# A hybrid encoder layer on eight cores: the first norm's factor moved behind the projections, and Silu as one function

## The chip, the cores and the metric

The kernel runs as one launch on the 8 cores of a Trainium2 chip. Each core has five engines with a queue of their own: TensorE (matmuls), VectorE, ScalarE, GpSimd and SyncE, which here only issues DMAs. The time is that of the slowest core in device microseconds. The median of three runs is 690.61 us (690.09 to 693.12). Each core computes a stretch of tokens of its own.

## The reference

The layer has a token mixer and a channel mixer, each between two norms. What the change touches is the start of the token mixer:

```python
def rms_norm(x, g):
    xf = x.astype(jnp.float32)
    y = xf * lax.rsqrt(jnp.mean(xf * xf, axis=-1, keepdims=True) + EPS)
    return (y * g.astype(jnp.float32)).astype(x.dtype)
...
h = rms_norm(x, norm_mix_pre)
proj = h @ w_in                       # q, k, v, z, x/B/C, dt_raw
...
xbc = jax.nn.silu(depthwise_conv(xbc, conv_w, conv_b))
dt = jax.nn.softplus(dt_raw + dt_bias)
...
y = (y.reshape(b, l, D_SSD) * jax.nn.silu(z)).astype(z.dtype)
```

The norm's factor, one number per token, multiplies every projection of that token. Eight heads of neighbourhood attention use q, k and v; sixteen heads of a bidirectional state-space scan use x, B, C and the step sizes dt. Their outputs are gated by silu(z), normalised, projected and added to the input, and a gated MLP follows.

## The kernel before, in words

Tokens lie along the free dimension, channels on partitions: x is eight slabs of 128 channels by 1032 columns, in three thirds of 344 columns. The scan's own window of the core has 258 columns. A matmul in full precision is made of three in a rounded format: `three` (L500 to L503) multiplies hi by hi, hi by lo and lo by hi, where hi is the rounded operand and lo what the rounding left. So weights and x are split: ScalarE writes hi (L937 for weights, L954 for x), and GpSimd or VectorE subtracts it to get lo (L1697 or L1268 for weights, L410 for x). Weights come as units of 128 by 1024 (`UNITS`), through a ring of three raw buffers and two split ones; `lo_on_vector` says which units' lo VectorE makes.

The order of the work is written out by hand. `JOBS` lists the projections and turns in the order of TensorE's list, and each job hands its PSUM bank to ScalarE, which reads it (`read_conv`, L998, and others). `before_job` and `after_job` say what ScalarE does around a read. Every engine's queue is a straight list, and semaphores with names join them: `h_full` (x normalised), `h_lo0`/`h_lo1`, `dt_done`, `da_ready`, `cs_done`, `qs_ready`, `conv_done`, `silu_done`, `seg_masked`. An instruction that waits holds all that stands behind it on its engine.

The front, before: ScalarE squares x (L944), VectorE and GpSimd add (L404, L405), TensorE sums over channels (L527), ScalarE takes the root (L922), VectorE the reciprocal (L1277), and then VectorE multiplies x by gain and factor in place (L1280). Then come the split (L954, L410), the step sizes' projection `steps` (L536, L537) and the two B tiles, conv 0 and 1, in thirds. `turned_steps` (L546) turns the step sizes to tokens; VectorE makes softplus and decays of them (L1322 to L1351); TensorE sums them (L577 to L581, the semaphore `cs_done`). They are saved to DRAM (L453, the cst job) and loaded back in the scan's layout by SyncE (`rows_of_sums`, L344), ahead of the weights of later units (L431) on the same queue.

The conv of a tile has five taps: the centre one with the bias on ScalarE (L1006), four on VectorE (L1293). Silu is x/2 times (1 + tanh(x/2)), with the half in the weights of the conv: Tanh on ScalarE (L1012) and one operation on VectorE (L1303 to L1308). In the scan, tile X(j) of eight is convolved and turned while tile j-1 is multiplied: VectorE runs `weighted_others`, `entering`, `passed_on`, `masked`, `y_of` and `masses` (L1464, L1467), ScalarE the Exp of the masked decays (L1017). `FILLS` puts k, q, v and z projections beside it. The z tiles gate the output with the same Tanh (L1116, L1474); attention's Exp is in `probabilities` (L1022). ScalarE holds one table of functions at a time, and an ACT_TABLE_LOAD stands where the next function needs another.

## Time and profile before

| | us |
|---|---|
| median of three runs | 690.61 |
| profiled execution | 690.66 |
| its span (core 0) | 688.9 |
| spans of the eight cores | 681.7 to 688.9 |
| TensorE busy | 611.5 (89%) |
| VectorE busy | 513.3 (75%) |
| ScalarE busy | 294.3 (43%) |
| GpSimd busy | 250.5 (36%) |

The span runs from the first to the last instruction of the slowest core; the profiled execution's own time holds 1.76 us around it. Busy shares are means over stages: the front (to about 123 us), the scan (to about 360 us), attention, and the output and MLP. A wait is read from the row of the instruction that waited, which names in square brackets its idle time and the engine that ended it.

### The profile page before, as it was taken

Reading aid. Unit: us, or ns where it says so; the run is one execution under the profiler, and the core shown is the slowest. Engines: PE = TensorE matmul, PEld = TensorE weight load, DVE = VectorE, ACT = ScalarE, POOL = GpSimd, SP = SyncE. Lnnn points to the kernel's source line nnn. Section 1 sums busy time; section 2 is a strip of 40 time slices with the busy share of each in tenths; the row PEclk is TensorE's granted clock in tenths of the full one; section 3 lists DMA queues with packets and bytes.
Section 4 is the critical chain, followed back from the end, with each engine's and each line's share of the span. In section 5 each row is a group of like instructions: output and inputs, shape, how many; then the busy total and the mean of one; then the engine's idle time right before and its main releaser. Section 6 shows DMA issues by size and latency. Waiting matters only on the chain.

```text
span 688.9 us, 10324 instructions; the slowest of 8 cores (681.7 to 688.9 us)
## 1 busy us (share of the span) xinstructions
PE 611.5 (89%) x3996; PEld 546.3 (79%) x3996; DVE 513.3 (75%) x825; ACT 294.3 (43%) x519; POOL 250.5 (36%) x138
## 2 busy tenths in 40 slices
PE   1499899899997999998878986896889999999994
PEld 0289798799996999998854355896789999999993
DVE  1895965767867669669766666658888888888885
ACT  4533353433333343245345456455444444444433
POOL 2541412511421421413156233104255555555551
PEclk9999999999999999999999996898999999999998
DMA  8500112401113112112224223373345566655541
GB/s 230 178 31 1 61 62 78 119 31 52 62 52 76 37 52 71 43 52 93 91 85 126 74 71 115 98 211 98 122 156 181 178 178 173 184 181 181 183 153 61
DMA packets 29024, 73.75 MB, mean 107 GB/s; under 512 B 2544, under 2 KB 13616, under 8 KB 28976
## 3 DMA queue, kind: packets, MB, share of 16 engines
q1 hardware_dynamic: 25868, 70.96, 34.0%
q10 hardware_dynamic: 3108, 2.13, 1.1%
q8 instruction: 32, 0.52, 0.3%
q14 instruction: 16, 0.13, 0.1%
HBM read 72.00 MB, written 1.08 MB: 106 GB/s over the span
## 4 chain that ended last, share of the span: by engine, by line
PE 47%; DVE 32%; issue 7%; ACT 7%; DMA 4%; POOL 2%; SPq 1%; ACTq 0%; DVEq 0%; POOLq 0%
PE bank L501 11%; PE bank L503 11%; PE bank L502 11%; DVE working L1658 4%; DVE normalised_rounded L1268 4%; ACT normalised_rounded L937 3%; DVE working_rounded L1666 2%; DVE working L1293 2%; DMA weights<-w_proj 2%; DVE inputs L1280 2%; DVE working L1659 2%; PE bank L654 2%; DMA inputs<-x 1%; DVE working L1660 1%; PE bank L678 1%
## 5 line engine op out<-in xcount | busy, mean ns | idle before, releaser
L501 PE MATMUL bank<-normalised_rounded,weights_rounded 128*128 128x344 f32 (+4 forms) x480 | 158.8, 331 | 12.2 <-POOL weights_rounded L1697 5.1
L503 PE MATMUL bank<-normalised_rounded,weights_rounded 128*128 128x344 f32 (+4 forms) x480 | 154.9, 323 | 0.0
L502 PE MATMUL bank<-normalised_rounded,weights_rounded 128*128 128x344 f32 (+4 forms) x480 | 154.8, 323 | 0.0
L1697 POOL TENSOR_TENSOR normalised_rounded<-normalised,normalised_rounded 128x1024 fp32r<-128x1024 f32 (+1 forms) x45 | 106.7, 2374 | 108.5 <-ACT normalised_rounded L937 108.5
L1697 POOL TENSOR_TENSOR weights_rounded<-weights,weights_rounded 128x1024 fp32r<-128x1024 f32 x27 | 68.2, 2527 | 123.2 <-ACT weights_rounded L937 123.2
L501 PEld LDWEIGHTS bank<-normalised_rounded,weights_rounded 128*128 128x128 f32 x480 | 93.2, 194 | 17.4 <-issue 6.3
L501 PE MATMUL bank<-inputs_rounded,normalised_rounded 128*128 128x258 f32 (+1 forms) x336 | 97.2, 289 | 1.7 <-POOL normalised_rounded L1697 1.5
L937 ACT CAST normalised_rounded<-normalised 128x1024 fp32r<-128x1024 f32 (+1 forms) x82 | 81.8, 1003 | 38.9 <-PE bank L503 38.0
L502 PEld LDWEIGHTS bank<-normalised_rounded,weights_rounded 128*128 128x128 f32 x480 | 93.4, 194 | 2.8
L503 PEld LDWEIGHTS bank<-normalised_rounded,weights_rounded 128*128 128x128 f32 x480 | 93.1, 194 | 2.7
L503 PE MATMUL bank<-inputs_rounded,normalised_rounded 128*128 128x258 f32 (+1 forms) x336 | 94.5, 281 | 0.0
L502 PE MATMUL bank<-inputs_rounded,normalised_rounded 128*128 128x258 f32 (+1 forms) x336 | 94.4, 281 | 0.0
L1293 DVE SCALAR_TENSOR_TENSOR working<-working 128x684 f32<-128x684 f32 (+2 forms) x88 | 81.2, 923 | 7.2 <-ACT working L1006 4.8
L501 PEld LDWEIGHTS bank<-inputs_rounded,normalised_rounded 128*128 128x128 f32 x336 | 63.2, 188 | 6.6 <-POOL normalised_rounded L1697 5.3
L502 PEld LDWEIGHTS bank<-inputs_rounded,normalised_rounded 128*128 128x128 f32 x336 | 63.6, 189 | 0.8
L503 PEld LDWEIGHTS bank<-inputs_rounded,normalised_rounded 128*128 128x128 f32 x336 | 63.4, 189 | 0.0
L1666 DVE TENSOR_TENSOR working_rounded<-working,working_rounded 128x256 fp32r<-128x256 f32 x22 | 49.2, 2239 | 15.9 <-ACT working_rounded L1238 15.9
L1268 DVE TENSOR_TENSOR normalised_rounded<-normalised,normalised_rounded 128x1024 fp32r<-128x1024 f32 (+1 forms) x37 | 45.3, 1225 | 15.5 <-ACT normalised_rounded L937 15.5
L998 ACT COPY working<-bank 128x344 f32<-128x344 f32 (+1 forms) x32 | 14.1, 440 | 83.3 <-PE bank L503 83.3
L1704 POOL TENSOR_TENSOR working<-working 86x1032 f32<-86x1032 f32 x8 | 15.7, 1964 | 92.4 <-DMA working<-sums_by_head 84.0
L1232 ACT ACTIVATE working<-working 128x256 f32<-128x256 f32 x22 | 9.2, 419 | 81.8 <-DVE working L1660 81.8
L1658 DVE TENSOR_SCALAR working<-working 128x256 f32<-128x256 f32 x22 | 38.9, 1767 | 0.8
(232 smaller groups left out, 1200.8 us busy)
## 6 DMA issues: line engine op xcount, KB each, us to landing
normalised<-w_gu SPq DMA_DIRECT2D x44, 512.0 KB, 4.6
weights<-w_proj SPq DMA_DIRECT2D x32, 512.0 KB, 3.5
normalised<-w_down_rows SPq DMA_DIRECT2D x22, 512.0 KB, 3.5
normalised<-w_out_tiles SPq DMA_DIRECT2D x16, 384.0 KB, 4.1
inputs<-x SPq DMA_DIRECT2D x6, 688.0 KB, 12.4
working<-bias SPq DMA_DIRECT2D x16, 240.0 KB
working<-sums_by_head ACTq DMA_DIRECT2D x6, 346.7 KB
inputs<-x SPq DMA_DIRECT2D x1, 1032.0 KB, 6.1
```

Source lines behind the costliest of these rows:

```text
L501: mm(out, hi_w, hi, start=first, stop=False)
L502: mm(out, hi_w, lo, start=False, stop=False)
L503: return mm(out, lo_w, hi, start=False, stop=last)
L654: m = mm(banks[6][:, i // 2 * P:i // 2 * P + P], at(BTOK + (NCH + i) * 256 + g * P, P), at(XWO + i * P, P), start=i % 2 == 0, stop=i % 2 == 1)
L937: copy(unit_hi(u), unit_raw(u)).then_inc(S["hi_split"], 1)
L998: m = copy(at(RAW[t % 2] + at0, width), turning(n)[:, 0:width])
L1268: tt(unit_lo(u), unit_raw(u), unit_hi(u).bitcast(F), ALU.subtract).then_inc(S["lo_vector"], 1)
L1293: m = stt(acc, at(RAW[t % 2] + o + i, wide), col("conv_w", 5 * t + i), acc, ALU.mult, ALU.add)
L1658: chained(ts(acc, normed[:, 0:OWN], col("fconv_w", 3 * p), col("fconv_b", p), ALU.mult, ALU.add))
L1666: tt(at_r(F_LO + p % 2 * OWN, OWN), act_, at_r(F_HI + p % 2 * OWN, OWN).bitcast(F), ALU.subtract).then_inc(S["f_lo"], 1)
L1697: tt(unit_lo(u), unit_raw(u), unit_hi(u).bitcast(F), ALU.subtract).then_inc(S["lo_pool"], 1)
L1704: tt(seg, seg, spread(of_pair(QSJ, j)[0:CH], CH), ALU.subtract).then_inc(S["seg_ready"], 1)
```

## The change

x reaches the core as six contiguous pieces, a half of the slabs by a third of the columns, so a row of a DMA is 5504 bytes where it was 1376. The first weights are loaded ahead of x. Projections take x times the norm's gain; the factor RSTD is kept in a place of its own and multiplied in later: on the conv tiles' raw projections (`scale`), on the step sizes (`inverse`), on k (`scale_keys`), on z (`scale_z`), on q in `query_block`, and on v through nine small matmuls that turn RSTD to keys (RK), and ScalarE's scale operand. GpSimd no longer makes lo of x; VectorE makes all of it and the lo of conv 1's weights. Silu is one function on ScalarE, and 25 table loads stand where 8 stood, because Silu and Exp are in different tables.

```diff
 # SyncE
-            sp.dma_start(at(DT_RAW, KD * 32), w_dt).then_inc(S["dt_w_in"], 16)
+            sp.dma_start(at(PRM, NPARAM), params).then_inc(S["params_in"], 16)
+            load(0)
             for i in range(6):
...
+                sp.dma_start(x_half(i), x[i]).then_inc(x_sem[i], 16)
                 if i == 1:
+                    sp.dma_start(at(DT_RAW, KD * 32), w_dt).then_inc(S["dt_w_in"], 16)
+                    load(1)
                 if i == 3:
+                    load(2)
 # TensorE
-            sum_of_squares(0)
-            sum_of_squares(1)
-            steps(0)
-            project("conv", 0, 0)
...
+            for p in range(3):
+                project("conv", 0, p)
+                steps(p)
+                sum_of_squares(p)
+                project("conv", 1, p)
             pe.wait_ge(S["const_in"], 16)
-            pe.wait_ge(S["root"], 2)
-            turned_steps(0, 6)
...
+            project("k", 0, 0)
+            turned_steps()
+            project("k", 0, 1)
+            project("q", 0, 0)
+            project("k", 1, 0)
             pe.wait_ge(S["da_ready"], 1)
...
+            pe.wait_ge(S["vt_rstd"], 1)
+            for i in range(9):
+                source = VT + i * CHUNK_KEYS if i < 8 else RSTD + KEY_PIECES[0][0]
+                m = mm(banks[5][0:CHUNK_KEYS, 480 + i:481 + i], at(source, CHUNK_KEYS), ident[:, 0:1], start=True, stop=True)
             m.then_inc(S["cs_done"], 1)
 # ScalarE
             def first_of_h(i):
-                act.wait_ge(S["h_full"], i + 1)
-                copy(half_piece(at_r(H_REGION, KD * L), i), half_piece(at(X_REGION, KD * L), i)).then_inc(S["h_hi"], 1)
+                act.wait_ge(x_sem[i], 16)
+                p, half = divmod(i, 2)
+                for k in range(4 * half, 4 * half + 4):
+                    activate(h_hi(k, p * PIECE, PIECE), x_in(k, p), ACT.Copy, scale=col("mix_pre", k)).then_inc(S["h_hi"], 1)
...
-                activate(at(RAW[t % 2], wide), at(ACC[t % 2], wide), ACT.Tanh).then_inc(S["tanh_done"], 1)
+                activate(acc, acc, ACT.Silu).then_inc(S["silu_done"], 1)
+            def z_silu(i):
+                act.wait_ge(S["z_scaled"], i + 1)
+                activate(at(Z + i * W, W), at(Z + i * W, W), ACT.Silu).then_inc(S["z_ready"], 1)
 # VectorE
+            def rest_of_h(i):
+                p, half = divmod(i, 2)
+                for k in range(4 * half, 4 * half + 4):
+                    dve.wait_ge(S["h_hi"], KD * p + k + 1)
+                    stt(h_lo(k, p * PIECE, PIECE), x_in(k, p), col("mix_pre", k), h_hi(k, p * PIECE, PIECE).bitcast(F), ALU.mult, ALU.subtract
+                        ).then_inc(S["h_lo"], 1)
+            def inverse(p):
+                rstd = at(RSTD + p * PIECE, PIECE)
+                dve.wait_ge(S["root"], p + 1)
+                chained(nc.vector.reciprocal(rstd, rstd))
+                dve.wait_ge(S["dt_copied"], p + 1)
+                steps = at(DT_T + p * PIECE, PIECE)[0:64]
+                tt(steps, steps, rstd[0:64], ALU.mult).then_inc(S["dt_scaled"], 1)
+            def scale(t, last=True):
+                o, wide = (0, W + 6) if t in C_TILES else (2 * PIECE, PIECE) if last else (0, 2 * PIECE)
+                dve.wait_ge(S["job_read"], JOB["conv", t, 0 if t in C_TILES else 2 if last else 1] + 1)
+                raw = at(RAW[t % 2] + o, wide)
+                tt(raw, raw, at(RSTD + o, wide), ALU.mult).then_inc(S["scaled"], 1)
...
             for t in B_TILES:
                 conv(t, last=False)
+            inverse(2)
+            scale(0)
+            scale(1)
...
+            for i in range(3):
+                scale_z(i)
             scan(NX - 1)
             y_of(NX - 1)
+            scale_z(5)
```

The order of instructions shows it at three places. First ScalarE at its start, before: L965 splits the step weights, L944 squares a piece of x, L937 splits weights, L922 takes the root, L954 splits x.

```order
L965 CAST working_rounded<-working 128x8x32
L944 ACTIVATE working<-inputs 128x1376 x2
L937 CAST weights_rounded<-weights 128x1024
L971 ACTIVATE working<-working 128x72
L944 ACTIVATE working<-inputs 128x1376
L922 ACT_TABLE_LOAD
L922 ACTIVATE working<-bank,working 128x344
L944 ACTIVATE working<-inputs 128x1376
L954 CAST normalised_rounded<-inputs 128x4x344 x2
L922 ACTIVATE working<-bank,working 128x344
```

And after: L925 splits weights, L943 makes hi of x with the gain, L932 squares, L968 splits the step weights, L1007 and L947 read projections, L910 is the root.

```order
L925 ACT_TABLE_LOAD
L925 CAST weights_rounded<-weights 128x1024
L943 ACTIVATE normalised_rounded<-inputs,working 128x344 x4
L932 ACTIVATE working<-inputs 128x1376
L943 ACTIVATE normalised_rounded<-inputs,working 128x344 x4
L968 CAST working_rounded<-working 128x8x32
L932 ACTIVATE working<-inputs 128x1376
L925 CAST weights_rounded<-weights 128x1024
L1007 COPY working<-bank 128x344
L947 COPY working<-bank 64x344
L943 ACTIVATE normalised_rounded<-inputs,working 128x344 x4
L910 ACT_TABLE_LOAD
```

The split of x stood behind the first root and VectorE's product; it now stands ahead of the root and needs only the DMA.

Second VectorE ahead of the step sizes' chain, before: L1277 is the reciprocal, L1280 the product, L410 lo of x, L1293 the conv taps, L1322 the chain's first operation.

```order
L1277 RECIPROCAL working<-working 128x344
L1280 SCALAR_TENSOR_TENSOR inputs<-inputs,working 128x344 x8
L410 TENSOR_TENSOR normalised_rounded<-inputs,normalised_rounded 128x4x344
L1277 RECIPROCAL working<-working 128x344
L1280 SCALAR_TENSOR_TENSOR inputs<-inputs,working 128x344 x8
L410 TENSOR_TENSOR normalised_rounded<-inputs,normalised_rounded 128x4x344
L1293 SCALAR_TENSOR_TENSOR working<-working 128x684 x8
L1322 TENSOR_TENSOR working<-bank,working 128x144 x2
```

And after: L1296 is lo of x, L403 and L404 add squares, L1313 multiplies a raw projection by the factor, L1351 the taps, L1303 the reciprocal, L1306 the factor on the step sizes, L1371 the chain's first operation.

```order
L1296 SCALAR_TENSOR_TENSOR normalised_rounded<-inputs,working,normalised_rounded 128x344 x4
L403 TENSOR_TENSOR working<-working 128x688
L404 TENSOR_TENSOR working<-working 128x344
L1313 TENSOR_TENSOR working<-working 128x688 x2
L1351 SCALAR_TENSOR_TENSOR working<-working 128x684 x8
L1303 RECIPROCAL working<-working 128x344
L1306 TENSOR_TENSOR working<-working 64x344
L1313 TENSOR_TENSOR working<-working 128x344 x2
L1371 TENSOR_TENSOR working<-bank,working 128x144 x2
```

The third reciprocal stood ahead of the taps and now stands behind them and behind two multiplications, and the chain behind it and behind two more.

Third ScalarE in the scan, where tile X3 ends and X4's weights are split, before: L1012 is Tanh, L1017 the Exp of the decays, L344 the next load of sums, L937 a split, L1084 a read of q, L998 a read of X4.

```order
L1012 ACTIVATE working<-working 128x1028 [waits conv_done]
L1017 ACTIVATE working<-working 86x1032 [waits seg_masked]
L344 DMA working<-sums_by_head 86x6x172 [waits y_done]
L937 CAST weights_rounded<-weights 128x1024 [waits job_done,w_in02]
L1084 ACTIVATE inputs<-bank 128x258 [waits job_done]
L937 CAST weights_rounded<-weights 128x1024 [waits job_done,w_in00]
L998 COPY working<-bank 128x344 [waits silu_done,job_done]
```

And after: L1017 is Silu, L1026 the Exp of the decays, L343 the load of sums, L925 a split, L1107 and L1007 the reads.

```order
L1017 ACT_TABLE_LOAD
L1017 ACTIVATE working<-working 128x1028 [waits conv_done]
L1026 ACT_TABLE_LOAD
L1026 ACTIVATE working<-working 86x1032 [waits seg_masked]
L343 DMA working<-sums_by_head 86x6x172 [waits y_done]
L925 CAST weights_rounded<-weights 128x1024 [waits job_done,w_in02]
L1107 ACTIVATE inputs<-bank 128x258 [waits job_done]
L925 CAST weights_rounded<-weights 128x1024 [waits job_done,w_in00]
L1007 COPY working<-bank 128x344 [waits silu_done,job_done]
```

A table load stands ahead of each of the two functions, and neither load has a wait of its own; the splits and reads keep their places behind.

## Rows read from the trace of the kernel before

**Rows 1.** Busy time by stretch: TensorE, its weight loads, VectorE, ScalarE, GpSimd; granted clock, DMA.

```profile
35.00:123.00 88.00, 79.46 (x502) 73.69 (x500) 62.60 (x92) 35.49 (x56) 27.02 (x13) 0.96 0.16 47
...
86.00:90.00 4.00, 4.00 (x23) 4.00 (x22) 3.82 (x9) 0.00 (x0) 0.03 (x1) 0.57 0.43 135
```

**Rows 2.** Waits of TensorE, 0 to 360 us: total, times, longest.

```profile
PE bank L527 <- DVE working L405: 12.0, 2, 10.7
```

**Rows 3.** Timeline of the front: start, duration, operation, what ended idle time before.

```profile
7.70 1.35 ACT L944 ACTIVATE working<-inputs 128x1376 f32<-128x1376 f32 x1 [2.35 <-DMA inputs<-x]
...
20.85 7.03 DVE L1280 SCALAR_TENSOR_TENSOR inputs<-inputs,working 128x344 f32<-128x344 f32 x8
...
22.46 2.61 POOL L1697 TENSOR_TENSOR weights_rounded<-weights,weights_rounded 128x1024 fp32r<-128x1024 f32 x1
...
34.86 0.42 PE L501 MATMUL bank<-normalised_rounded,weights_rounded 128*128 128x344 f32 x1
...
66.64 1.52 PE L546 MATMUL bank<-working 64*128 64x32 f32 x12
```

**Rows 4.** Timeline from the B turn to X0's third part, four engines.

```profile
99.24 0.60 PE L593 MATMUL bank<-working 128*86 128x128 f32 x4
...
106.11 2.42 DVE L1374 TENSOR_TENSOR working<-working 128x96 f32<-128x96 f32 x1
...
108.62 0.29 SPq L344 DMA_DIRECT2D working<-sums_by_head  x1
...
108.96 7.20 SPq L431 DMA_DIRECT2D weights<-w_proj  x2
...
121.64 1.04 ACT L937 CAST weights_rounded<-weights 128x1024 fp32r<-128x1024 f32 x1 [7.78 <-DMA weights<-w_proj]
...
123.08 0.42 PE L501 MATMUL bank<-normalised_rounded,weights_rounded 128*128 128x344 f32 x1 [2.47 <-ACT working L998]
```

**Rows 5.** Timeline of VectorE, step sizes: the chain's first row and last.

```profile
68.20 0.52 DVE L1322 TENSOR_TENSOR working<-bank,working 128x144 f32<-128x144 f32 x2 [2.42 <-PE bank L546]
...
83.65 0.17 DVE L1351 TENSOR_TENSOR working<-working 128x16 f32<-128x16 f32 x1
```

**Rows 6.** Groups by line and shape, 0 to 360 us: busy, mean ns, idle before.

```profile
L1012 ACT ACTIVATE working<-working 128x1028 f32<-128x1028 f32 x10 | 10.6, 1064 | 18.8 <-DVE working L1293 18.8
...
L1006 ACT ACTIVATE working<-working 128x344 f32<-128x344 f32 x10 | 6.7, 675 | 0.3
...
L1308 DVE SCALAR_TENSOR_TENSOR working<-working 128x1028 f32<-128x1028 f32 x10 | 12.2, 1223 | 1.2 <-ACT working L1012 1.1
...
L1293 DVE SCALAR_TENSOR_TENSOR working<-working 128x684 f32<-128x684 f32 x40 | 38.6, 966 | 5.4 <-ACT working L1006 4.3
...
L1277 DVE RECIPROCAL working<-working 128x344 f32<-128x344 f32 x3 | 6.9, 2299 | 1.2 <-ACT working L922 1.2
```

**Rows 7.** Timeline of ScalarE around a table load.

```profile
492.01 1.28 ACT L1232 ACT_TABLE_LOAD   x1
...
494.50 0.42 ACT L1232 ACTIVATE working<-working 128x256 f32<-128x256 f32 x1 [1.21 <-DVE working L1660]
```

**Rows 8.** Timeline in the scan: X3's first part; X4's weights and first part.

```profile
193.55 0.45 ACT L998 COPY working<-bank 128x344 f32<-128x344 f32 x1 [2.07 <-PE bank L503]
...
194.56 0.49 PE L625 MATMUL bank<-working 128*120 128x128 f32 x3
...
215.22 1.03 ACT L937 CAST weights_rounded<-weights 128x1024 fp32r<-128x1024 f32 x1
...
218.57 0.40 PE L501 MATMUL bank<-normalised_rounded,weights_rounded 128*128 128x344 f32 x1 [3.68 <-DVE weights_rounded L1268]
```

**Rows 9.** Timeline at the z tiles: z3's split, X7's masses, work behind z3.

```profile
324.42 1.03 ACT L937 CAST weights_rounded<-weights 128x1024 fp32r<-128x1024 f32 x1
...
329.53 0.76 DVE L1467 TENSOR_TENSOR working<-working 86x258 f32<-86x258 f32 x2
...
334.20 1.05 PE L654 MATMUL bank<-working 128*128 128x128 f32 x8
```

309 lines of the change are left out of this document (152 added, 157 removed).

## The prediction

> **What bounds the kernel now.** I read the page's busy shares first (the table above): TensorE is busy for most of the span, VectorE next, ScalarE for less than half. So the kernel is bound by TensorE, except where TensorE waits. The busy time by stretch shows where that is: from 35 to 123 us TensorE is busy 79.5 of 88 us, and for part of that at half speed (a granted clock of 0.57 of full speed from 86 to 90 us) [rows 1]. The waits of TensorE then say on what: 12.0 us on the sums of squares [rows 2], and after that on the normalised x. The timeline of the front shows the chain. The first half third of x has landed at 7.70 (ScalarE starts its squares), VectorE multiplies x by gain and factor from 20.85 to 27.88, and the first projection starts only at 34.86 [rows 3]. Everything before that is the norm of one third of x.
>
> What matters next is the handover to the scan over the eight x tiles. The third part of tile X0 starts at 123.08, 2.47 us late, behind a split of weights that starts at 121.64 as soon as its DMA lands. That DMA was issued at 108.96, right behind the load of the decay sums at 108.62 on the same queue [rows 4]. The sums need the step sizes' chain on VectorE, which begins at 68.20 and whose last row starts at 83.65 [rows 5], then matmuls, exponentials and a save. So the front's work on TensorE and this chain reach the scan through one queue.
>
> **What the change removes, and the front that follows.** The projection needs no factor any more: x times gain is split as soon as it lands. The prices come from rows that stand near. The hi part is 24 ScalarE copies of 344 columns with a scale pointer: between a fourth of the 1376-column Square at 7.70, 0.34 [rows 3], and the 344-column affine at 0.675 [rows 6], I take 0.6. The lo part is 24 VectorE operations like those at 20.85: 8 took 7.03 us beside GpSimd, 0.88 each [rows 3].
>
> With the first weights ahead of x, I place their split, which takes 1.04 [rows 4], at about 6.6, since x, a third larger, had landed at 7.70. GpSimd's lo part at 2.61 [rows 3] then ends at 10.2, and the first projection starts at about 10.3, not 34.86. It is then fed by x: the second half lands near 11.5, ScalarE's eight copies end near 14.5, and the last lo near 15.3. A matmul costs 0.158 us on average (79.46 us for 502) [rows 1]. One third of x is 48 matmuls of projections, 16 of the steps and 2 of the squares, 10.4 by that price; I take 11.2, since the squares' two are in full precision. The first third ends at 23.7 behind its data, the second at 36.2 and the third at 47.4, with one short stall.
>
> Then k0's first part ends at 52.4, with 1.9 allowed for a wait on its lo weights, which are split only shortly before. The step sizes' turn now waits for all three reciprocals to be applied, and VectorE does the third one only after two first conv parts: twice four taps of 0.97, then 2.30 for the reciprocal [rows 6]. That is done at 56.8: a new stall of 4.4. The 36 small matmuls cost about 4.4 (12 of them 1.52 [rows 3]), so the step chain begins at 61.2 instead of 68.20. Its length, 68.20 to 83.74, stays 15 to 15.5 [rows 5], and its sums start at 76.2 instead of 83.9, after another short stall, as only three projection parts cover it. The sums' 20 matmuls and nine new small ones for V's factor (from 0.13, as the 12 above, to 0.25; I take 0.22, 2.0 in all) end at 80.5. k1's second part, 24 matmuls that begin at half speed after the idle time as those from 86 to 90 us did [rows 1], leads to the B turn at 87.7, against 99.24 [rows 4]: 11.5 earlier.
>
> From here the queue counts. The sums' load stood behind VectorE's query sums, 2.42 us from 106.11, and these behind a Silu on VectorE that is gone. I give the load the 11.5 of the B turn and those 2.4, 13.9 before 108.62: 94.7 [rows 4]. The weights behind it take the same 12.6 to land. X0's third part starts at 109.2. With 0.8 more from a half-speed piece that I count half, the gain at the handover is **14.7**. The bounds: without the two new stalls (4.4) it is 19; if VectorE's taps, split and scales run at the price beside GpSimd and the turn comes 5 to 6 later, it is 9.
>
> **What it adds behind the handover.** Per x tile VectorE loses the Silu operation (1.22 for 1028 columns) and gains two multiplications by the factor (688 and 344 columns, by that row's length 0.8 and 0.4, I take 0.9 and 0.5): almost even. ScalarE loses a Tanh of 1.06 for a Silu that I price alike [rows 6], and gains two table loads, since Silu and Exp alternate: 17 loads more in all.
>
> Does a load add to the path? The row of a load before shows 1.28 us, and it starts at 492.01 while its ACTIVATE waits for VectorE until 494.50: the load runs inside the wait [rows 7]. The Silu's load is issued before the wait for the conv, so it is covered. The Exp's load stands between two operations with their data at hand and costs 1.28. So ScalarE is free 1.3 later behind each tile's last conv tap. In most tiles nobody notices: in the middle of the scan ScalarE reads the next tile's first part at 193.55, after 2.07 idle, and TensorE comes to the V turn that needs its bank only at 194.56 [rows 8]. By the new chain it would read at 193.75: a slack of 0.8.
>
> The Trainium skill, page "ScalarE: Activation LUTs", section "What ACT_TABLE_LOAD costs", states 1283 ns for the load and some 1380 ns of drain, about 2.66 us for each switch. The load agrees with the row of 1.28; the drain does not show in it, and by the page's figure two switches would be an estimated 5.3 us per tile.
>
> Where the split stands behind the Exp, it does show. For X4 it started at 215.22, its lo waited for VectorE's Silu, and TensorE started at 218.57 after 3.68 of wait [rows 8]. Ahead of that split stood Tanh and Exp; now a load of 1.28 is added, the last tap comes about 0.95 later (the scale's 0.5 and as much for GpSimd beside it), and the 1.0 is saved that the lo waited for VectorE's Silu (the split ended at 216.25, the lo, 1.22 long, began at about 217.3): **+1.3** with rounding; from 0 to 2.3.
>
> The z tiles: the split of z3 began at 324.42 [rows 9]. Now it stands behind the Silu of z0, which waits for z0's scale on VectorE behind the masses, whose last row ended at 330.29. Less the Silu on VectorE (1.23), plus 0.95 of later taps and 0.4 for the scale, that is 330.4; Silu 0.4, split 1.03, lo 2.61 make 334.5, and 24 matmuls of 258 columns (three fourths of 0.158 each) 337.4 against 334.20, where the next work began [rows 9]. That is +3.2, and I take **3.0**, since GpSimd's lo no longer runs beside VectorE then; from 0, if all of that lies beside other work of TensorE, to 4, at the low clock that followed idle time at 86 us [rows 1]. At the start of attention the probabilities stand behind the last z's Silu and one table load: between nothing and two loads, 2.6, I take **0.7**, nearer to hidden.
>
> DMA rows of 5504 bytes instead of 1376 are in the front's arrival. The second x load at the end is two DMAs; a wait far ahead of its use, I cost it at nothing, and at most one load's latency of 2 us if that lead is gone.
>
> **Sum.** The profiled execution took 690.66 (its span 688.9 and 1.76 around it), level with the median of 690.61. 690.66 − 14.7 + 1.3 + 3.0 + 0.7 = **681.0**.
>
> **Rivals.**
> 1. The losses are hidden: the tables load inside waits everywhere, and z's scale comes before it is wanted. For it: VectorE loses Silu and TensorE is behind by 0 in most tiles. Against it: the split of X4 and of z3 had no slack in the rows [rows 8, 9]. Time: 690.66 − 14.7 = 676.
> 2. The front is won but only part of it reaches the scan: VectorE does the lo of x, an extra lo of weights and the scales before the step chain, beside GpSimd, and the third reciprocal comes 6 to 7 late. For it: one reciprocal is 2.30 and 8 operations stretched to 7.03 [rows 3, 6]. Against it: the chain starts 7 before it did, and the taps it stands behind are in the sum. Handover 8, losses 5: 687.7.
> 3. Slower than before. The table switch drains ScalarE, so that a tile's two switches put it 4 to 5 us later behind the taps. It decides as soon as the delay passes the slack of 0.8 [rows 8]: one load of 1.28 and a drain as long again is 2.6, past it by 1.8 to 2 in six tiles, 12; X4 pays 2.8, the z tiles' eight functions 4 more and attention 1; with the listed losses of 5 the sum is +25 against 14.7: about 701. For it: 17 loads. Against it: the load of 492.01 ended at 493.29 inside a wait with nothing else to be seen [rows 7]. The Trainium skill's page "ScalarE: Activation LUTs" (section "What ACT_TABLE_LOAD costs") counts such a drain into every switch, and by that rule this rival would hold.
>
> That the change doesn't do what it says I leave out: the order of instructions shows the normalisation behind the projections.
>
> **How the numbers follow.** Forecast 0.60, first rival 0.14, second 0.17, third 0.09. 0.5% (3.45 us) is about what a measurement of this kernel can tell from no change: faster is below 687.2, slower above 694.1. The forecast's own range is 676 to 687 (a handover of 19 or 9, and losses of 5). Faster: 0.60 and 0.14 and a fourth of the second, 0.78. Same: the rest of the second, 0.12. Slower: 0.10. The range that should hold 8 in 10 cuts the third rival, the slower part of the second and the lower end of the first: 674.5 to 689.5.
>
> **What would show it.** The first projection near 10 us, the third part of conv1 done near 47, the sums' load issued near 95, X0's third part near 109; a stall of TensorE on the scaled steps of 3 to 6 us near 52; ScalarE's table loads of 1.28 with the Exp straight behind; TensorE's wait on the lo of X4 up from 3.68 by about 1; the wait on z3's lo near 330. A handover less than 8 earlier, or a wait of TensorE on ScalarE in each tile, would make the prediction wrong.

## The result: slower, and the profile after

The kernel after takes 703.41 us (median of four runs, 697.65 to 706.71), and the kernel before, run beside it, 691.62 (690.09 to 693.12). The ratio is 1.0164 with a 95% interval of 1.0131 to 1.0196: slower by 1.6%, where 681.0 was forecast.

The profiled execution after is the fastest of the four, 697.65. Its page begins, and its busy shares are:

```profile
span 695.9 us, 10434 instructions; the slowest of 8 cores (691.5 to 695.9 us)
...
PE 619.7 (89%) x4014; PEld 557.3 (80%) x4014; DVE 528.8 (76%) x842; ACT 324.2 (47%) x584; POOL 239.7 (34%) x134
```

TensorE is busy 8 us longer than before, though it was given only 18 small matmuls more, by the trace's count. The median core's span went from 685.5 to 693.9, +8.4, and these 8.4 are what the traces account for. In the three other runs the slowest core's span is 701.6 to 704.9, at a mean clock of 0.941 to 0.945 (0.950 in the profiled run); that these runs lie up to 9 us above the profiled one is not explained here. In some runs, of either kernel and of the experiments, two to four cores, sometimes more, hold a lower clock throughout; such cores are left out of all means and medians over cores, and the runs that they lengthen most out of all ratios.

The front answers rows 1 and 3. Busy time by stretch after (columns as in [rows 1]):

```profile
0.00:35.00 35.00, 23.83 (x129) 21.68 (x130) 20.89 (x28) 23.27 (x38) 11.65 (x13) 1.00 0.69 216
55.00:70.00 15.00, 13.24 (x50) 12.03 (x51) 7.13 (x13) 4.09 (x9) 2.35 (x1) 0.54 0.10 35
82.00:94.00 12.00, 12.00 (x52) 10.72 (x52) 5.00 (x13) 5.11 (x8) 0.00 (x0) 0.57 0.04 17
35.00:123.00 88.00, 78.32 (x462) 72.50 (x461) 59.52 (x89) 36.12 (x64) 22.50 (x10) 0.86 0.17 48
```

TensorE now works 23.8 us of the first 35, where it had only the squares to do. But from 35 to 123 it makes 462 matmuls where it made 502, in about the same busy time [rows 1]: the granted clock of the stretch is 0.86 and was 0.96. It is 0.54 from 55 to 70 us and 0.57 from 82 to 94, so nearly all of both stretches runs at the lower of the two levels, 1.2 GHz. Counted over all eight cores, a core is at the lower level for 6.0 us ahead of conv 2 before, and for 23.9 after: 13.7 in the first of these stretches and 10.2 in the second, on nearly every core. Over the whole span it is 73.8 where it was 43.6, and the 17.9 ahead of conv 2 are the largest part of the 30 more.

TensorE's timeline shows where (L494 are projections, L539 the step sizes' turn, L563 and L571 the sums and the factor for V, L583 the B turn):

```profile
10.49 0.63 PE L494 MATMUL bank<-normalised_rounded,weights_rounded 128*128 128x344 f32 x1 [10.49 <-DVE normalised_rounded L1296]
...
49.63 0.36 PE L494 MATMUL bank<-normalised_rounded,weights_rounded 128*128 128x272 f32 x1 [2.08 <-POOL weights_rounded L1743]
...
56.76 7.88 PE L539 MATMUL bank<-working 64*128 64x32 f32 x36 [3.84 <-DVE working L1306]
...
81.50 0.42 PE L563 MATMUL bank<-working 128*128 128x48 f32 x2 [1.19 <-DVE working L1400]
...
84.37 3.65 PE L571 MATMUL bank<-working 128*120 128x1 f32 x18
87.88 0.77 PE L494 MATMUL bank<-normalised_rounded,weights_rounded 128*128 128x512 f32 x1
...
96.04 1.28 PE L583 MATMUL bank<-working 128*86 128x128 f32 x9
```

The first projection starts 24.4 us earlier than in [rows 3], and the stall behind k0's first part is 3.84. Then 36 small matmuls take 7.88, 0.22 each, where twelve took 1.52, 0.13 each, in [rows 3], at a granted clock of 1.00 (66 to 69 us). The B turn comes at 96.04, only 3.2 ahead of [rows 4], and by the medians over the cores 1.3.

VectorE's chain of the step sizes, which answers [rows 5]:

```profile
64.68 0.52 DVE L1371 TENSOR_TENSOR working<-bank,working 128x144 f32<-128x144 f32 x2 [7.12 <-PE bank L539]
...
74.67 2.51 DVE L1387 TENSOR_TENSOR working<-working 128x288 f32<-128x288 f32 x1
...
77.21 2.60 DVE L1392 SCALAR_TENSOR_TENSOR working<-working 128x144 f32<-128x144 f32 x2
...
81.28 0.17 DVE L1400 TENSOR_TENSOR working<-working 128x16 f32<-128x16 f32 x1
```

It runs from 64.68 to 81.4, 16.7 where it took 15.5. The rows of 2.51 and 2.60 lie beside two splits on GpSimd that begin at 74.30; without that, the same two lines take 0.46 and 0.53 (in e1_factor, below).

Behind the handover, medians over the cores of the time between the first matmuls of two projections (conv 2 is the first C tile):

| stretch | before | after | |
|---|---|---|---|
| start to conv 0 | 34.5 | 12.2 | −22.3 |
| conv 0 to k0 | 38.4 | 39.1 | +0.7 |
| k0 to conv 2 | 30.3 | 50.7 | +20.4 |
| conv 2 to X0 | 8.9 | 8.3 | −0.5 |
| X0 to v0 | 16.5 | 12.7 | −3.7 |
| X1 to X2 | 26.4 | 30.1 | +3.7 |
| X2 to z0, mean | 152.4 | 157.1 | +4.7 |
| of it q2 to X4 | 11.1 | 12.6 | +1.5 |
| z0 to z7 | 32.4 | 36.1 | +3.7 |
| z7 to the end | 337.6 | 339.5 | +1.8 |

Of the 22.3 us won at the start, k0 to conv 2 gives back 20.4. v0 then starts 5.5 earlier than before (122.5 against 128.0), and the rest, 13.9, is lost behind it.

### The profile page after: what moved, and what is told of

Same layout as the page of the kernel before. It is cut to its first block, busy times and chain, and to the rows that moved or that the text cites. A ratio compares the mean times of both kernels' runs of the same rounds, so it can differ in the third digit from the quotient of the medians.

```text
span 695.9 us, 10434 instructions; the slowest of 8 cores (691.5 to 695.9 us)
## 1 busy us (share of the span) xinstructions
PE 619.7 (89%) x4014; PEld 557.3 (80%) x4014; DVE 528.8 (76%) x842; ACT 324.2 (47%) x584; POOL 239.7 (34%) x134
## 4 chain that ended last, share of the span: by engine, by line
PE 53%; DVE 27%; ACT 8%; issue 7%; POOL 3%; DMA 1%; SPq 0%; ACTq 0%; DVEq 0%; POOLq 0%
PE bank L494 13%; PE bank L496 12%; PE bank L495 12%; DVE working L1351 3%; DVE working L1704 3%; DVE normalised_rounded L1288 3%; ACT normalised_rounded L925 2%; DVE working_rounded L1712 2%; POOL weights_rounded L1743 2%; PE bank L880 1%; PE bank L666 1%; PE bank L881 1%; PE bank L882 1%; DVE working L1705 1%; PE bank L539 1%
## 5 line engine op out<-in xcount | busy, mean ns | idle before, releaser
L494 PE MATMUL bank<-normalised_rounded,weights_rounded 128*128 128x344 f32 (+4 forms) x480 | 163.6, 341 | 28.8 <-POOL weights_rounded L1743 14.4
L495 PE MATMUL bank<-normalised_rounded,weights_rounded 128*128 128x344 f32 (+4 forms) x480 | 158.2, 329 | 0.0
L496 PE MATMUL bank<-normalised_rounded,weights_rounded 128*128 128x344 f32 (+4 forms) x480 | 158.0, 329 | 0.0
L494 PEld LDWEIGHTS bank<-normalised_rounded,weights_rounded 128*128 128x128 f32 x480 | 96.3, 201 | 35.6 <-issue 28.6
L1743 POOL TENSOR_TENSOR weights_rounded<-weights,weights_rounded 128x1024 fp32r<-128x1024 f32 x26 | 62.8, 2414 | 157.9 <-ACT weights_rounded L925 157.9
L925 ACT CAST normalised_rounded<-normalised 128x1024 fp32r<-128x1024 f32 (+1 forms) x82 | 81.8, 1002 | 38.8 <-PE bank L496 38.0
L495 PEld LDWEIGHTS bank<-normalised_rounded,weights_rounded 128*128 128x128 f32 x480 | 96.4, 201 | 3.3
L494 PE MATMUL bank<-inputs_rounded,normalised_rounded 128*128 128x258 f32 (+1 forms) x336 | 97.1, 289 | 1.6 <-POOL normalised_rounded L1743 1.6
L496 PEld LDWEIGHTS bank<-normalised_rounded,weights_rounded 128*128 128x128 f32 x480 | 95.8, 200 | 3.2
L1351 DVE SCALAR_TENSOR_TENSOR working<-working 128x684 f32<-128x684 f32 (+2 forms) x88 | 88.7, 1010 | 6.3 <-ACT working L955 3.9
L494 PEld LDWEIGHTS bank<-inputs_rounded,normalised_rounded 128*128 128x128 f32 x336 | 63.2, 188 | 6.6 <-POOL normalised_rounded L1743 5.7
L1288 DVE TENSOR_TENSOR normalised_rounded<-normalised,normalised_rounded 128x1024 fp32r<-128x1024 f32 (+1 forms) x37 | 45.3, 1224 | 15.4 <-ACT normalised_rounded L925 15.4
L1313 DVE TENSOR_TENSOR working<-working 128x688 f32<-128x688 f32 (+2 forms) x22 | 22.7, 1041 | 22.2 <-ACT working L1007 22.2
```

Source lines behind the costliest of these rows:

```text
L494: mm(out, hi_w, hi, start=first, stop=False)
L495: mm(out, hi_w, lo, start=False, stop=False)
L496: return mm(out, lo_w, hi, start=False, stop=last)
L925: copy(unit_hi(u), unit_raw(u)).then_inc(S["hi_split"], 1)
L1288: tt(unit_lo(u), unit_raw(u), unit_hi(u).bitcast(F), ALU.subtract).then_inc(S["lo_vector"], 1)
L1313: tt(raw, raw, at(RSTD + o, wide), ALU.mult).then_inc(S["scaled"], 1)
```

## The experiments

Theories: **A**, TensorE runs at its lower clock behind the new stall and in the small matmuls, and so the front is late. **C**, the rest is the price of Silu and its table loads, by a drain (the third rival) or by order. **D**, in tile X1 ScalarE and VectorE are late through the scaling of k. **E**, in some tiles the factor's product on VectorE meets GpSimd. A kernel is the kernel after with the edit shown, unless told otherwise. The trace counts each of the small matmuls twice: V's nine as 18, the 18 of the step sizes' turn as 36. The last row takes all runs of a kernel, where the others are read from its profiled one: single runs of one kernel differ by up to 6 us there (e5 and e7 had one), so smaller differences of spans say little, while the stretches repeat more closely. In this row the kernel before is given as its medians beside the experiments.

| stretch, us | before | after | e1 | e2 | e3 | e4 | e5 | e6 | e7 | e8 | e11 |
|---|---|---|---|---|---|---|---|---|---|---|---|
| lower clock ahead of conv 2, mean | 6.0 | 23.9 | 21.0 | 17.1 | 17.9 | 6.8 | 23.9 | 23.9 | 23.0 | 7.0 | 7.4 |
| k0 to conv 2 | 30.3 | 50.7 | 47.7 | 48.4 | 45.8 | 30.3 | 50.7 | 50.7 | 50.7 | 39.6 | 39.6 |
| X1 to X2 | 26.4 | 30.1 | 29.5 | 29.4 | 29.6 | 26.8 | 29.1 | 29.4 | 30.0 | 29.7 | 28.5 |
| X2 to X3 | 25.6 | 26.4 | 26.9 | 26.6 | 26.7 | 25.6 | 28.2 | 25.7 | 25.7 | 29.2 | 25.7 |
| X3 to q2 | 17.9 | 17.9 | 17.9 | 17.9 | 18.1 | 17.9 | 17.9 | 19.7 | 17.9 | 18.1 | 17.9 |
| q2 to X4 | 11.1 | 12.6 | 12.8 | 13.2 | 13.0 | 11.6 | 12.9 | 15.4 | 14.5 | 12.6 | 13.8 |
| z0 to z7 | 32.4 | 36.1 | 34.9 | 35.6 | 35.6 | 34.3 | 34.1 | 36.8 | 36.8 | 36.2 | 35.6 |
| z7 to the end | 337.6 | 339.5 | 338.5 | 340.9 | 340.0 | 338.5 | 340.4 | 339.3 | 339.5 | 338.9 | 338.9 |
| span, median core | 685.5 | 693.9 | 689.1 | 693.2 | 687.6 | 687.6 | 692.5 | 699.0 | 692.6 | 689.1 | 678.3 |
| the same, all runs | 684.5 to 685.2 | 694.3 | 692.0 | 692.5 | 689.2 | 685.9 | 692.5 | 698.2 | 692.5 | 685.2 | 679.5 |

**e1_factor: the third reciprocal between the two conv parts.**

```diff
-            for t in B_TILES:
-                conv(t, last=False)
+            conv(0, last=False)
             inverse(2)
+            conv(1, last=False)
             scale(0)
```

> The changed kernel with one step moved on VectorE: the third reciprocal (and its product with the step sizes) stands between the two first conv parts instead of behind both. Theory A (the gain of the front is lost because TensorE stalls on the scaled step sizes, 3.8 us at 52.9, and then runs the small matmuls and k0 at half clock, 13.7 us): no stall there, the 36 small matmuls in about 4.4 us instead of 7.9, the step chain begins near 57 instead of 64.7, the B turn 7 to 8 us earlier than 96.0, and the whole 6 to 8 us faster than the changed kernel, about level with the kernel before. Theory B (VectorE's chain beside GpSimd sets the handover, the clock does not matter): the chain begins only the 3.8 us of the stall earlier, and the whole gains under 4. Theory C (the loss sits in ScalarE's table loads in the scan): under 1 us.

The stall is gone: the 36 matmuls start at 54.13 with no wait and take 4.78. But k0 to conv 2 is only 3.0 shorter. VectorE's chain in this kernel:

```profile
58.95 0.52 DVE L1371 TENSOR_TENSOR working<-bank,working 128x144 f32<-128x144 f32 x2 [1.50 <-PE bank L539]
59.51 2.49 DVE L1374 SCALAR_TENSOR_TENSOR working<-working 128x288 f32<-128x288 f32 x1
...
66.18 5.48 DVE L1382 SCALAR_TENSOR_TENSOR working<-working 128x288 f32<-128x288 f32 x7
71.69 2.60 DVE L1383 SCALAR_TENSOR_TENSOR working<-working 128x288 f32<-128x288 f32 x1
...
75.17 0.46 DVE L1387 TENSOR_TENSOR working<-working 128x288 f32<-128x288 f32 x1
```

It starts 5.7 earlier and ends only 3.6 earlier, at 77.75, for now it meets three splits on GpSimd (at 59.31, 68.93 and 71.58) instead of two, and TensorE waits 3.10 for it at 77.89. So the stall is gone and the small matmuls are cheaper, but VectorE's chain beside GpSimd is the next bound. The 6 to 8 us of theory A aren't reached: over all runs the median core gains 2.3 on the kernel after. The ratio to before is 1.0049 [0.9973, 1.0125], undecided.

**e2_fill: the stall filled with 24 matmuls whose results nobody reads.**

```diff
             project("k", 0, 0)
+            pe.wait_ge(S["root"], 2)
+            for i in range(24):
+                mm(banks[7][:, 0:PIECE], unit_hi(UNIT["k", 0], i % KD * P, P), h_hi(i % KD, 0, PIECE), start=True, stop=True)
             turned_steps()
```

> The changed kernel with 24 matmuls of 344 columns added, whose results nobody reads, in TensorE's stall ahead of the turn of the step sizes (3.8 us of work in a wait of 3.8). Nothing else is moved. Theory A (clock): with the stall filled the granted clock stays at 1.0 through the small matmuls, which take about 4.4 us instead of 7.9, the step chain begins near 61.2 instead of 64.7, and the B turn comes 3 to 5 us earlier. Theory B (the clock does not matter, the stall and VectorE do): the turn begins at the same 56.8, or up to 0.5 later, and the whole is the same or slightly slower.

The turn starts where it did, but behind a busy TensorE. First the turn, then the stretch of [rows 1]'s view:

```profile
53.00 3.96 PE L552 MATMUL bank<-normalised_rounded,weights_rounded 128*128 128x344 f32 x24
56.99 5.44 PE L539 MATMUL bank<-working 64*128 64x32 f32 x36
```

```profile
55.00:70.00 15.00, 14.97 (x74) 13.13 (x73) 9.43 (x17) 4.09 (x9) 2.35 (x1) 0.77 0.10 35
```

The same 36 matmuls take 5.44 instead of 7.88 and the clock of the stretch is 0.77 instead of 0.54, with nothing else changed. The stall costs clock behind it, beside its own 3.84 us. It isn't the only cause: with no idle time ahead of the small matmuls a core is still 6.8 us at the lower level from there on, where it was 13.7. k0 to conv 2 gains 2.3, less than expected, since the clock still falls in the second stretch. No ratio can be given for this run, nor for e3 to e7; the medians over cores stand for them.

**e3_vt: V's nine small matmuls moved from behind the sums to behind k0's second part.**

```diff
             project("k", 0, 1)
+            pe.wait_ge(S["vt_rstd"], 1)
+            for i in range(9):
+                ...
             project("q", 0, 0)
...
-            pe.wait_ge(S["vt_rstd"], 1)
-            for i in range(9):
-                ...
             m.then_inc(S["cs_done"], 1)
```

> The changed kernel with one step moved on TensorE: the nine small matmuls for V's factor stand behind k0's second part instead of behind the sums of the step sizes, where ScalarE and VectorE wait for them. Theory A (clock): besides the 3.4 us that they take there at half clock, the half-clock stretch from 83 us shortens from 10.2 to 3.4 to 6.8, and the B turn comes 4 to 6 us earlier. Theory B (only their own length): 2 to 3.5 us earlier, and the half-clock stretch stays 10.2 long. Theory C (the scan's table loads): nothing under either, as the scan gives it back.

k0 to conv 2 is 4.9 shorter, as theory A has it, and the second stretch keeps its clock:

```profile
82.00:94.00 12.00, 12.00 (x66) 10.33 (x66) 5.15 (x13) 7.71 (x14) 0.00 (x0) 0.86 0.12 44
```

66 matmuls run in the 12 us that held 52, and V's 18, now at a granted clock of 1.00 (72.6 to 74.6 us), take 1.95 where they took 3.65. The time at the lower clock in the second stretch falls from 10.2 to 3.4 on a core.

**e4_silu: the kernel before, with Silu as one function and nothing else changed.**

```diff
-                activate(at(RAW[t % 2], wide), at(ACC[t % 2], wide), ACT.Tanh).then_inc(S["tanh_done"], 1)
+                activate(acc, acc, ACT.Silu).then_inc(S["silu_done"], 1)
...
-                    activate(at(ZT + i % 2 * W, W), at(Z + i * W, W), ACT.Tanh).then_inc(S["z_tanh"], 1)
+                    activate(at(Z + i * W, W), at(Z + i * W, W), ACT.Silu).then_inc(S["z_ready"], 1)
...
-            silu(0)
```

> The kernel before with one part of the change alone: Silu as one ScalarE function in the conv tiles and in z, in place of Tanh with VectorE's product; the norm, x's layout and all orders stay. Theory A (the change's loss is mainly in the front): 0 to +4 us, tile X0 and the z tiles giving some of it, since a table load stands between Silu and Exp. Theory C (table switches on ScalarE set the scan): each tile later by a load, and by a drain if there is one, 8 to 20 us slower, a wait of TensorE or VectorE on ScalarE in each tile. If the losses are all hidden: -2 to +1, as VectorE is free of 1.22 us per tile.

The median core takes 687.6, 2.1 more than before, and over all runs 1.4 more than the 684.5 beside it. By stretches it loses 0.4 in X1 to X2, 0.5 at X4, 1.8 in the z tiles and 0.9 behind them, gains 1.9 up to v0, and loses nothing in the other tiles. No drain is seen. ScalarE at a switch:

```profile
208.62 1.28 ACT L1021 ACT_TABLE_LOAD   x1
209.92 1.06 ACT L1021 ACTIVATE working<-working 86x1032 f32<-86x1032 f32 x1
```

The Exp starts 0.02 behind the end of its load. By the third rival's drain six tiles would have been about 2 later each; they are 0 later.

**e5_keys_z: the scaling of k0 and k1, and z's scale and Silu, moved later.**

```diff
-            scale_keys(0)
-            scale_keys(1)
...
-                if j in (2, 6):
-                    scale_keys(2 + j // 4)
-            for i in range(3):
-                scale_z(i)
+                if j in (1, 2, 4, 6):
+                    scale_keys({1: 0, 2: 2, 4: 1, 6: 3}[j])
...
-                if kind == "z" and i not in (0, 3):
-                    z_silu(i - 1)
+                for z_ in {("z", 5): (0, 1, 2), ("z", 6): (3, 4, 5), ("z", 7): (6, 7)}.get((kind, i), ()):
+                    z_silu(z_)
```

> The changed kernel with two late steps moved. First, the multiplication of k0 and k1 by the factor (5.9 us on VectorE from 113 us, stretched beside GpSimd) goes from ahead of tile X0's conv into tiles X1 and X4. Theory D (VectorE, loaded with the new multiplications, is what holds tile X0, so that the gain of the front is given back between X1's and X2's first part, 30.1 us against 26.4 before): that stretch falls to 26.5 to 28. If the table load behind Silu is what holds it: it stays near 30. Second, the Silu and the scaling of z0 to z4 go behind z5 and behind the scan's last step, so that no split of weights waits for them: from z0 to z7 36.1 us becomes 32.5 to 34; if the scaling's time on VectorE is the cause and not its place, it stays near 36.

z0 to z7 gains 2.1, which is what the scale and the Silu ahead of the splits cost there. X1 to X2 gains only 1.0 of the 3.7 it had lost: theory D falls for the most part. X2 to X3 grows by 1.9, with a scaling of k in it. What holds X1 after is ScalarE. Its timeline after, and TensorE behind it:

```profile
132.62 1.06 ACT L1017 ACTIVATE working<-working 128x1028 f32<-128x1028 f32 x1 [5.18 <-DVE working L1351]
133.70 1.28 ACT L1026 ACT_TABLE_LOAD   x1
134.99 1.06 ACT L1026 ACTIVATE working<-working 86x1032 f32<-86x1032 f32 x1
135.96 0.73 ACT L1104 COPY working<-bank 128x320 f32<-128x320 f32 x2
...
136.83 0.62 PE L613 MATMUL bank<-working 128*120 128x128 f32 x4 [1.85 <-ACT working L1104]
138.03 0.66 PE L494 MATMUL bank<-normalised_rounded,weights_rounded 128*128 128x344 f32 x1 [0.57 <-ACT working L1007]
```

ScalarE waits 5.18 for X0's last tap with the read of V's second part queued behind Silu, load and Exp, 3.3 us in all, and TensorE waits 1.85 for that read and 0.57 for the next; before, it had no wait in this stretch. A core is also at the lower clock for 1.7 us there (0 before). That the taps come late because TensorE is earlier in X0 by 3.7 than it was is argued, not tested.

**e6_late: the product of the next tile behind the hand-on of this one.**

```diff
-                else:
-                    scale(X0 + j + 1, last=False)
                 entering(j)
                 passed_on(j)
+                if not last:
+                    scale(X0 + j + 1, last=False)
```

> The changed kernel with the first scaling of the next x tile (128x688, VectorE) behind the step that passes the state on, where it stood in front of it. Theory E (in single tiles this operation meets GpSimd, takes 4 to 5 us instead of 0.9 and holds the state, so that TensorE stalls and the clock falls; in the profile 14 of its 80 executions took over 2 us): no tile between X2 and X8's start is over 27.5 us long on any core (now up to 29.6), TensorE's waits on the state's step go, but each tile's conv comes about 1.8 later, and X4's wait on its weights' lo grows by 1 to 2 us. If theory E is wrong: the long tiles stay as many.

Behind theory E stands a row of the kernel after. VectorE's and GpSimd's timeline where X2 is slow, and TensorE behind it:

```profile
169.36 1.91 POOL L1750 TENSOR_TENSOR working<-working 86x1032 f32<-86x1032 f32 x1 [12.49 <-DMA working<-sums_by_head]
170.22 4.13 DVE L1313 TENSOR_TENSOR working<-working 128x688 f32<-128x688 f32 x1 [2.82 <-ACT working L1007]
171.23 2.39 POOL L1743 TENSOR_TENSOR weights_rounded<-weights,weights_rounded 128x1024 fp32r<-128x1024 f32 x1
174.27 0.60 DVE L1459 TENSOR_SCALAR working<-bank,working 128x128 f32<-128x128 f32 x2
...
178.00 2.17 PE L666 MATMUL bank<-working 128*86 128x128 f32 x12 [1.40 <-DVE working L1475]
```

The product takes 0.87 when it meets nothing. Here it ends 0.73 behind two GpSimd operations that follow one another, and holds what TensorE needs. 16 of its 80 executions on the eight cores take over 2 us, nine of them 3.8 to 4.9. The longest X2 to X3, X5 to X6 and X6 to X7 on any core are 29.3, 27.9 and 29.6, where they were 25.6, 26.6 and 25.6. In e6_late they are 26.2, 27.3 and 26.7, so most of the excess is gone; but X3 to q2 loses 1.8, q2 to X4 2.8 and X7 to z0 1.9, because the taps now start later. The median core takes 699.0, worse than after: the mechanism holds, the cure doesn't.

**e7_pool: the same product on GpSimd, between its own two operations.**

```diff
                     differences(t - X0)
+                    if t > X0:
+                        pool.wait_ge(S["job_read"], JOB["conv", t, 1] + 1)
+                        raw = at(RAW[t % 2], 2 * PIECE)
+                        tt(raw, raw, at(RSTD, 2 * PIECE), ALU.mult).then_inc(S["scaled_first"], 1)
```

> The changed kernel with that same first scaling of tiles X1 to X7 on GpSimd, behind its own difference of the decays, so that it can't run beside it. Theory E: the long tiles go as in the run before, without the conv coming later; VectorE is 0.9 us per tile less busy; from X2 to z0 the stretches are those of the kernel before within 0.5 us each. If a GpSimd that is busier makes the weights' lo late: new waits of TensorE on GpSimd's lo of 1 to 2 us per tile.

GpSimd takes 1.40 for it, and it can't meet itself:

```profile
168.90 1.91 POOL L1753 TENSOR_TENSOR working<-working 86x1032 f32<-86x1032 f32 x1 [12.04 <-DMA working<-sums_by_head]
...
170.77 1.40 POOL L1780 TENSOR_TENSOR working<-working 128x688 f32<-128x688 f32 x1
...
172.12 2.41 POOL L1746 TENSOR_TENSOR weights_rounded<-weights,weights_rounded 128x1024 fp32r<-128x1024 f32 x1
```

On the four cores counted the longest X2 to X3, X5 to X6 and X6 to X7 are 25.6, 26.6 and 25.6, as before. It costs 1.9 at X4, whose lo then comes later.

**e8_front: the moves of e1 and e3, k1's second part ahead of the sums and q1 ahead of the B turn.**

```diff
             project("k", 1, 0)
+            project("k", 1, 1)
             pe.wait_ge(S["da_ready"], 1)
...
-            project("k", 1, 1)
-            turned_b(0)
             project("q", 1, 0)
+            turned_b(0)
```

> The changed kernel with four steps of the front moved: the third reciprocal between the first conv parts, V's nine small matmuls behind k0, and two projections (k1's second part ahead of the sums of the step sizes, q1 between the sums and the B turn) in the places where TensorE waited. Theory A (the front's gain is lost to idle time and to the half clock that follows it, 24 us of it on each core): half-clock time before 100 us falls from 24 to under 10 us, from k0's start to conv 2's start takes 41 to 43 us instead of 50.7, and the gain is kept up to X0's third part at least: 8 us faster than the changed kernel there. If VectorE's chain alone sets it: 46 or more.

Busy time by stretch in e8_front, against the rows after:

```profile
55.00:70.00 15.00, 15.00 (x81) 13.54 (x81) 12.76 (x17) 5.62 (x11) 3.52 (x2) 0.77 0.11 35
...
35.00:123.00 88.00, 81.52 (x511) 75.57 (x510) 68.59 (x99) 39.26 (x71) 26.98 (x12) 0.94 0.21 60
```

511 matmuls where the kernel after made 462, and a clock of 0.94. k0 to conv 2 is 11.1 shorter, v0 starts at 111.8, 16.2 before the kernel before: more than the 14.7 that was forecast. Yet the ratio is 1.0022 [0.9987, 1.0056]: X1 to z0 gives most of it back. The mean of X2 to z0 rises to 161.5, with tiles of up to 30.0: the product takes 3.8 us or more in 17 of its 80 executions, where it was nine, as theory E says. The front was one of two causes, and its repair alone only brings the kernel level with the one before.

**e9_all: e8, e7, e5 with k later still, and the Silu of X0 behind the read of V's second part. e11_all_again is the same kernel, and e10_prob adds an edit at attention's start.**

```diff
-                if job in late:
-                    j = late.index(job)
+                if job in late_end:
+                    j = late_end.index(job)
...
+            late_end = [("v", 0, 1)] + late[1:]
```

> The changed kernel with the repairs together: the four steps of the front moved (as in the run with the front), the first scaling of X1 to X7 on GpSimd, the Silu and scaling of z0 to z4 late, k0's and k1's scaling in tiles X4 and X5, and in tile X0 the Silu behind the read of v0's second part. Theory A, E and the z tiles together: the front keeps its 11 us; from X1 to X2 27 to 28.5 us instead of 30.1 (the V turn no longer waits for ScalarE behind Silu, load and Exp); no tile of X2 to X7 over 27 us on any undisturbed core; z0 to z7 34.2 instead of 36.1. In all 4 to 8 us faster than the kernel before, ratio 0.988 to 0.995. If the parts don't add (TensorE is held elsewhere as soon as one wait goes): no faster than the run with the front alone, ratio 1.00.

The ratio is 0.9892 [0.9717, 1.0066], undecided, from runs of 685.08, 686.26 and 687.47. The long tiles are gone (X2 to X3 25.65 on every core), and the median core takes 679.4. X1 to X2 is 28.1, 2.0 better than after and 1.7 above before: the wait for V's second part has gone, and one of 1.83 for the read of X1's first part, behind Silu, load and Exp, has taken its place.

```diff
-                if job == ("z", 7, 0):
+                if job == ("z", 6, 0):
                     probabilities(0)
```

> As the run with all repairs, with the first Exp of attention ahead of z7's read and Silu (where the kernel before has it) instead of behind. If the start of attention is late because that Exp stands behind z7's Silu and a table load: from z7 to the end 1 to 2 us less than in the run with all repairs (the kernel before takes 337.6, the changed one 339.5). If two more table loads between the first and the second Exp cost what is won, or attention's start is hidden behind TensorE: the same within 0.5.

z7 to the end is 339.3 against 339.5 in e9_all: the first probabilities' place is not what attention and the rest lose. What these 1.8 us are stays open; Silu alone brings 0.9 of them (e4_silu).

> The kernel with all repairs once more on another chip, since the first gave 685.1, 686.3 and 687.5 us with an interval of 0.972 to 1.007. If the stretches of its profile hold: 684 to 688 us, a ratio to the kernel before of 0.990 to 0.996 with an interval below 1. If the first chip favoured it: 0.997 to 1.003.

Timed again, the same kernel takes 686.32 (median of eleven) against 690.39: a ratio of 0.9941 [0.9921, 0.996]. It is faster than both kernels, by some 4 us and 17 us; the second figure compares runs of two chips, each with its own before at 690 to 692. The repairs are shown only together here: e9 has the front, the product, the late scalings and the Silu of X0 in one kernel.

## Why the prediction was wrong

**Up to the step sizes' turn it came out on the profiled core, in part by luck.** First projection 10.49 (forecast 10.3), k0 behind a wait of 2.08 (1.9), a stall of 3.84 (4.4), the turn at 56.76 (56.8). But the conv taps ahead of the third reciprocal took 9.54 and not 7.8, the lo of x 0.59 each and not 0.88, and the terms listed don't say when the taps begin, so 56.8 can't be added up from them. On the median core the first projection starts at 12.2 and the turn at 58.1; the start gained 22.3, not 24.6. On five cores the first weights land late: their split starts at 6.7 to 7.3, on the three others, the profiled one among them, at 5.1 to 5.6 (forecast 6.6).

**The step that failed first is the price of the 36 small matmuls.** "About 4.4" by [rows 3] was 7.88, as those rows ran at full clock and these at the lower one, behind a stall. From here on the lateness adds up, on the profiled core: the chain of step sizes begins 3.5 late, ends 5.2 late (16.7 long, not 15 to 15.5, beside GpSimd), the sums and V's matmuls end at 88.0, 7.5 late (6.5 us, not 4.3; V's 18 alone 3.65, not 2.0, a price that e3 shows to hold at full clock), and the B turn is 8.3 late. [Rows 1] held a stretch at 0.57 and the prediction used it, but for one projection part and one piece more, not for what stands directly behind the new stall. e2_fill and e3_vt show both stretches to be the clock's, e1_factor the chain to be a bound of its own.

**The queue's part held.** The load of sums and X0's third part were forecast at 94.7 and 109.2, 14.5 apart; they came at 102.53 and 116.68, 14.2 apart:

```profile
102.53 0.30 SPq L343 DMA_DIRECT2D working<-sums_by_head  x1
...
102.88 6.07 SPq L424 DMA_DIRECT2D weights<-w_proj  x2
...
115.20 1.05 ACT L925 CAST weights_rounded<-weights 128x1024 fp32r<-128x1024 f32 x1 [3.87 <-DMA weights<-w_proj]
```

The handover gained 5.5 by v0's start (by X0's third part 6.4 on the two profiled cores and 3.9 by the medians), not 14.7, and its bounds, 9 to 19, were too high at both ends: the lower one priced late taps, and not the clock.

**The losses behind it were half counted.** X4's sum came out (+1.3 forecast, +1.5), but by luck. The wait for X4's lo was to grow by about 1 and shrank by 1.0 (medians 3.66 and 2.65); the wait for q3's lo from GpSimd, just ahead, grew by 1.0 (1.23 and 2.23), and a core is at the lower clock for 3.4 us there, where it was 0.2. First q3 before, then q3 and X4 after:

```profile
211.81 0.36 PE L501 MATMUL bank<-normalised_rounded,weights_rounded 128*128 128x258 f32 x1 [1.24 <-POOL weights_rounded L1697]
```

```profile
216.25 0.49 PE L494 MATMUL bank<-normalised_rounded,weights_rounded 128*128 128x258 f32 x1 [3.78 <-POOL weights_rounded L1743]
...
223.51 0.63 PE L494 MATMUL bank<-normalised_rounded,weights_rounded 128*128 128x344 f32 x1 [2.62 <-DVE weights_rounded L1288]
```

The z tiles were nearly right (+3.0, +3.7), with a wait for z3's lo of 3.2 by the median that was not there before, as forecast, and 1.4 more on z1's. Attention's +0.7 was 1.8. Two terms weren't in the sum at all: X1's +3.7, and some 3 us in X2 to X7. "Almost even" counted VectorE's products by their length and left out what they meet on GpSimd, though [rows 3] showed what such a product can meet, a split of 2.61. The gap of 18.1 us on the median core, −9.7 forecast and +8.4 measured, is thus 9.2 of handover (2.3 of it lost at the start), 3.7 of X1, 3.4 in X2 to z0, 0.7 in the z tiles and 1.1 behind them.

**Rivals.** The second had the place (a front won of which only part arrives, through VectorE beside GpSimd) but not the size, and stopped short of a loss. The third named nearly the time, 701, for a reason that isn't there: Exp starts 0.01 to 0.02 behind its load's end (133.70 and 134.99 after; e4_silu). The first is out. The Trainium skill, page "ScalarE: Activation LUTs", section "What ACT_TABLE_LOAD costs", has the load at 1283 ns and a drain of some 1380 ns; the load agrees with 1.28 in every row here, and no row here shows the drain where ScalarE's operation ahead of the load had ended. In e4, with 28 loads where 8 stood, Silu as one function costs 1.4 to 2.1 us in all; with no drain to be seen, order is what is left.

## What to carry to other kernels

Work that moves earlier leaves holes where it stood: a small group of matmuls behind a new stall is to be priced at both clock levels, and the filling of such a hole belongs to the change. An operation that is added to an engine is to be laid against what the other engine does at that moment, by its worst row, as one late product held a tile of 25.6 us by up to 4.0. And a change that only moves a bound shows its worth with its neighbours repaired: the same edits that lost 1.6% gain 0.6% with the front filled, the product on GpSimd and the scalings later.

## What the runs showed of the hardware

The granted clock was 0.54 from 55 to 70 us, though TensorE was busy 13.24 of these 15 us: it lay at the lower level behind a stall of 3.84 and stayed there through the 36 small matmuls and into the projection behind them, 13.7 us on a core. With the stall filled it was 0.77, and a core was 6.8 us at the lower level from the small matmuls on, with no idle time ahead of them. From 82 to 94 TensorE was busy for all of 12.00 us at 0.57; with 18 of the small matmuls elsewhere, at 0.86.

A VectorE operation on two operands in SBUF took 4.13 instead of 0.87 beside two GpSimd operations, and ended behind the second. In the z tiles one such product of 258 columns, 0.37 alone, took 2.40 beside a split of 2.34. The Trainium skill, page "SBUF — State Buffer", section "SBUF: two separate sides", has it that a VectorE operation with two SBUF inputs and a GpSimd operation that reads SBUF shut each other out for the whole instruction. The rows agree, and add that a waiting product may lose to a second GpSimd operation as well: the split began at 171.23, when the product had stood since 170.22.
